# Cached keys, values and decays gathered in runs of rows, in a decoder step with attention, GLA and experts

**Profile.** How to read it: one execution, slowest core, us unless ns; L and a number is a source line. 1 busy time by engine, 2 the same in 40 slices (tenths; PEclk the granted TensorE clock), 3 DMA queues, 4 the chain that set the end, 5 groups by cost and what they waited for, 6 DMA issues and landing times.

```text
span 1245.7 us, 15292 instructions
## 1 busy us (share of the span) xinstructions
PE 1163.0 (93%) x6044; PEld 583.8 (47%) x6044; DVE 328.1 (26%) x685; ACT 176.0 (14%) x348; POOL 48.2 (4%) x95
## 2 busy tenths in 40 slices
PE   7999999999999999898989989998998988899997
PEld 4788756688543443434343435344242424243333
DVE  3289975323221020111101111111021011103123
ACT  3133232200211100200020011002000200020102
POOL 1032122100000000000000000000000000000000
PEclk9999999999999999999999998999999999999999
DMA  9998999999799999999999999999999999999995
GB/s 341 358 370 312 377 355 372 405 406 369 295 406 429 428 427 427 429 429 428 428 429 418 428 427 404 429 428 428 426 428 428 428 429 428 429 428 428 421 417 207
DMA packets 72700, 500.76 MB, mean 402 GB/s; under 512 B 9049, under 2 KB 11171, under 8 KB 43836
## 3 DMA queue, kind: packets, MB, share of 16 engines
q1 hardware_dynamic: 65840, 478.38, 93.2%
q0 software_dynamic: 6576, 21.42, 4.8%
q10 hardware_dynamic: 220, 0.09, 0.0%
HBM read 496.48 MB, written 3.38 MB: 401 GB/s over the span
## 4 chain that ended last, share of the span: by engine, by line
PE 69%; DMA 24%; DVE 2%; ACT 2%; issue 1%; SPq 1%; DVEq 0%
PE ps L1083 23%; DMA ring<-in_w_d 16%; PE ps L520 12%; PE ps L1170 11%; DMA early<-in_w_d 8%; PE ps L1267 4%; PE ps L1024 4%; PE ps L425 3%; PE ps L869 2%; PE ps L934 2%; PE ps L967 2%; PE ps L477 1%; SPq L2548 1%; ACT oT L1583 1%; PE ps L1040 1%
## 5 line engine op out<-in xcount | busy, mean ns | idle before, releaser
L1083 PE MATMUL ps<-ring,zone 128*64 128x512 f32 x1488 | 414.2, 593 | 6.6 <-DMA ring<-in_w_gu 2.8
L1170 PE MATMUL ps<-ring,oT 128*64 128x512 f32 x784 | 237.5, 617 | 31.3 <-DMA ring<-in_w_d 18.2
L1083 PEld LDWEIGHTS ps<-ring,zone 128*64 128x64 f32 x1488 | 132.4, 137 | 221.6 <-issue 218.1
L520 PE MATMUL ps<-early,ring 128*128 128x264 f32 x640 | 150.7, 392 | 2.3 <-DVE early L1748 1.4
L2211 DVE TENSOR_SCALAR zone<-ps 128x1024 f32<-128x1024 f32 x14 | 17.1, 1224 | 477.8 <-PE ps L1083 455.4
L1170 PEld LDWEIGHTS ps<-ring,oT 128*64 128x64 f32 x784 | 72.8, 142 | 148.5 <-issue 125.2
L520 PEld LDWEIGHTS ps<-early,ring 128*128 128x128 f32 x640 | 120.5, 192 | 31.2 <-issue 8.9
L1083 PE MATMUL ps<-zone 128*64 128x512 f32 x284 | 114.8, 593 | 0.0
L1083 PE MATMUL ps<-early,zone 128*64 128x512 f32 x240 | 98.8, 593 | 0.0
L1560 ACT ACTIVATE ps<-zone 128x1024 f32<-128x1024 f32 x14 | 14.4, 1027 | 450.9 <-DVE zone L2211 450.9
L1083 PEld LDWEIGHTS ps<-zone 128*64 128x64 f32 x284 | 35.4, 137 | 75.0 <-issue 74.1
(11 more groups left out here) (405 smaller groups left out, 957.5 us busy)
## 6 DMA issues: line engine op xcount, KB each, us to landing
ring<-in_w_gu SPq DMA_DIRECT2D x93, 2048.0 KB, 26.9
ring<-in_w_d SPq DMA_DIRECT2D x45, 2048.0 KB, 22.2
zone<-in_w_gu SPq DMA_DIRECT2D x16, 2048.0 KB, 25.3
early<-in_w_gu SPq DMA_DIRECT2D x15, 2048.0 KB, 31.2
ring<-in_w_ada SPq DMA_DIRECT2D x12, 2048.0 KB, 12.3
ring<-in_w_in SPq DMA_DIRECT2D x18, 1024.0 KB, 11.5
early<-in_w_d SPq DMA_DIRECT2D x8, 2048.0 KB, 24.3
zone<-in_w_d SPq DMA_DIRECT2D x7, 2048.0 KB, 19.6
```

The lines of the kernel that those rows point to most:

```text
L520: ins = pe.matmul(bank[0:width, 0:T], w[:, k, c0:c0 + width], hT[:, k, :], start=(k == 0), stop=(k == KT - 1))
L1083: ins = pe.matmul(ps[64 * j:64 * j + CAP, c, :], xg[:, k, 2 * par + j, :], rows, start=False, stop=(k == KT - 1), skip_group_check=True)
L1170: ins = pe.matmul(ps[64 * j:64 * j + CAP, 4 + c, :], hidT[:, k, j * CAP:(j + 1) * CAP], w[j][:, kk, c * 512:(c + 1) * 512], start=(k == 0) ...
```

**Timings so far.**

| what | value |
|---|---|
| time, median of 3 (lowest to highest) | 1247.42 us (1243.9 to 1248.2) |
| the profiled execution, its span | 1247.54 us, 1245.7 us |
| PE busy | 1163.0 us, 93% |
| DVE busy | 328.1 us, 26% |
| POOL busy | 48.2 us, 4% |
| DMA, mean over the span | 402 GB/s |
| packets | 72700, of them 9049 under 512 B |
| PE busy, 0 to 40 us | 31.04 us |
| PE busy, 160 to 180 and 180 to 200 us | 18.12 us and 17.88 us |

**Task.**

```
k_past = cache_k[layer][page_table].reshape(db, n_pages * PAGE_SIZE, H_A, DH_A)
v_past = cache_v[layer][page_table].reshape(db, n_pages * PAGE_SIZE, H_A, DH_A)
f_past = cache_logf[layer][page_table].reshape(db, n_pages * PAGE_SIZE, H_A)
...
suffix = lax.cumsum(lp, axis=1, reverse=True) - lp      # lp = logf_past
ck = jnp.concatenate([-suffix, cum_new], axis=1)
...
s = einsum(q, k) * scale + cq - ck ; p = softmax(s) ; o = einsum(p, v)
```

**Patch.** A partition now takes 8 consecutive rows of one page (16 partitions to a page: partition p holds rows 8(p mod 16) to 8(p mod 16)+7 of page p/16), so one indirect transfer of GpSimd fetches the keys of a sample, in 128 runs of 16 KB. The values come in two gathers an item, of runs of 8 KB, and the decays in eight gathers of 128 runs of 256 B each. The numbers of the runs are worked out on the chip from the page table by a small matmul. All gathers are issued by GpSimd; SyncE issues none. The keys of samples 0 and 1 are issued one behind the other after the key matrix has landed. The values are used in pairs of items. The suffix sums run along the eight rows of a partition on VectorE, and one matmul of 64 columns adds what lies in later partitions.

```diff
+RUN = PAGES * PAGE // P
...
             turn_tokens(range(6, KT))
+            pe.wait_ge(sig("row_numbers"), 3)
+            pe.wait_ge(sig("page_rows"), 1)
+            bank = vector_bank()
+            vector_filled(pe.matmul(bank[:, 0:NS], page_of_row, pages_f, start=True, stop=True), "rows_at")
...
-            pe.wait_ge(sig("lf_rows"), 16)
-            bank = vector_bank()
-            for h in range(HA):
-                ins = transpose(bank[:, h * 64:(h + 1) * 64], lf_rows[:, h:h + HA * (PAGE - 1) + 1:HA])
-            vector_filled(ins, "past_lf")
...
-            vector_filled(pe.matmul(bank[:, :], ones[:, :], past_lf.rearrange("p a b -> p (a b)"),
-                                    start=True, stop=True), "page_sums")
...
-            vector_filled(pe.matmul(bank[:, :], after[:, :], past_lf.rearrange("p a b -> p (a b)"),
-                                    start=True, stop=True), "in_page_suffix")
+            vector_filled(pe.matmul(bank[:, 0:HA * NS], after[:, :], lf_total, start=True, stop=True), "later_rows")
...
             def cached_values(i):
-                item, group = f"V{i}", i // 4
-                arrived(pe, item)
-                pe.wait_ge(*second_half_landed(item))
...
+                items, group = (f"V{i}", f"V{i + 1}"), i // 4
+                for item in items:
+                    arrived(pe, item)
...
-                if s == 6:
-                    cached_values(1)
...
-                elif s in (5, 7, 8):
-                    cached_values(s - 5)
+                elif s in (6, 8):
+                    cached_values(s - 6)
...
-                cached_values(4 + i)
-            cached_values(6)
+                if i == 0:
+                    cached_values(4)
...
-            cached_values(7)
+            cached_values(6)
...
-                elif item[0] in "KV":
...
-                    load_pages(sp, item, 0, landed[s], freed[earlier])
...
+            pool.wait_ge(sig("page_rows"), 3)
+            for b in range(NS):
+                gather_rows(lf_rows[:, b * RUN * HA:(b + 1) * RUN * HA], lf_runs, rows_at[:, b:b + 1], sig("lf_rows"))
+
+            def load_keys(b):
+                s, _ = landing[f"K{b}"]
+                pool.wait_ge(*freed[slot_before(f"K{b}")])
+                gather_rows(ring[:, s, :], k_runs, rows_at[:, b:b + 1], gathered(f"K{b}")[0])
+
+            def load_values(i):
+                s, _ = landing[f"V{i}"]
+                samples, half = values_in(f"V{i}")
+                pool.wait_ge(*freed[slot_before(f"V{i}")])
+                for n, b in enumerate(samples):
+                    gather_rows(ring[:, s, n * 2048:(n + 1) * 2048], v_runs, half_rows_at[:, half, b:b + 1],
+                                gathered(f"V{i}")[0])
 
             arrived(pool, "ka")
-            second_half("K0")
+            load_keys(0)
+            load_keys(1)
```

More of the change, by code:

```diff
@@ L121, in decoder_step @@
         w_alpha_sb = sb("w_alpha_sb", [48, 256])
-        pages_row = sb("pages_row", [1, NS * PAGES], I32)
-        pages_col = sb("pages_col", [NS * PAGES, 1], I32)
+        pages_sb = sb("pages_sb", [PAGES, NS], I32)
+        row_no = sb("row_no", [P, 1])
+        rows_at = sb("rows_at", [P, NS], I32)
+        half_rows_at = sb("half_rows_at", [P, 2, NS], I32)
         modT = sb("modT", [P, 48, 9])
@@ L170, in decoder_step @@
         gbT = part(zone, ALLP, 8448, KT, T)
-        past_lf = tok[:, 0, 0:512].rearrange("p (a j) -> p a j", j=PAGES)
+        past_bias = tok[:, 0, 0:512].rearrange("p (a j) -> p a j", j=PAGES)
         past_suffix = tok[:, 0, 512:1024].rearrange("p (a j) -> p a j", j=PAGES)
@@ L205, in decoder_step @@
         vb_rows = rows_512[0:NS, :]
-        lf_rows = gla_S[0:NS * PAGES, :, :, :].rearrange("p a b c -> p (a b c)")
+        lf_rows = gla_S[:, :, :, :].rearrange("p a b c -> p (a b c)")[:, 0:NS * RUN * HA]
+        page_of_row = part(attn_flat, slice(0, PAGES), 1024, P)
         xg = part(zone, ALLP, 2112, KT, 4, CAP)
@@ L261, in decoder_step @@
         q_shift = dec_max[:, 0:36].rearrange("p (i c) -> p i c", c=9)
+        lf_total = dec_top
         dec_diag = tiny(HA * NS, HA * NS)
+        pages_f = dec_diag[0:PAGES, 0:NS]
         dec_inv = tiny(P, HA, NS)
@@ L329, in decoder_step @@
             s = SLOT_OF[item]
-            slot_count[s] += 16 * (PAGES // 2 if item[0] in "KV" else 2 if item in WIN else 1)
+            slot_count[s] += 0 if item[0] in "KV" else 16 * (2 if item in WIN else 1)
             landing[item] = (s, slot_count[s])
@@ L342, in arrived @@
         def arrived(eng, item):
-            eng.wait_ge(landed[landing[item][0]], landing[item][1])
+            eng.wait_ge(*(gathered(item) if item[0] in "KV" else (landed[landing[item][0]], landing[item][1])))
         def gate_up_done(n, first, gone):
@@ L360, in expert_load, with gathered, values_in @@
             return q * 24 + at_, slot, (q * 3 + (at_ // PLACES + 1)) * 16 + slot_count[slot]
-        def page_of(item, n):
-            i = int(item[1:])
[L365 to L383, removed]
+        def gathered(item):
+            s, _ = landing[item]
+            before_ = [other for other in ITEMS[:ITEMS.index(item) + 1] if other[0] in "KV" and landing[other][0] == s]
+            return sig(f"gathered{s}"), sum(16 if other[0] == "K" else 32 for other in before_)
+        def values_in(item):
+            i = int(item[1:])
+            return [4 * (i // 4) + 2 * (i % 2) + n for n in range(2)], (i % 4) // 2
         block = ctx.enter_context(nc.Block())
@@ L416, in _, with release @@
             used = [0]
-            def release(ins, item):
+            def release(ins, *items):
                 ins.then_inc(items_used, 1)
                 used[0] += 1
-                freed[item] = (items_used, used[0])
+                for item in items:
+                    freed[item] = (items_used, used[0])
             def transpose(out, in_):
@@ L629, in _ @@
             to_tokens("k", kT, 2)
+            tiles("fqk", 256, "kb", [1])
             pe.wait_ge(sig("tri"), 5)
-            from_vector("past_lf")
+            pe.wait_ge(sig("lf_total"), 1)
             bank = vector_bank()
-            vector_filled(pe.matmul(bank[:, :], ones[:, :], past_lf.rearrange("p a b -> p (a b)"),
-                                    start=True, stop=True), "page_sums")
-            tiles("fqk", 256, "kb", [1])
-            bank = vector_bank()
-            vector_filled(pe.matmul(bank[:, :], after[:, :], past_lf.rearrange("p a b -> p (a b)"),
-                                    start=True, stop=True), "in_page_suffix")
+            vector_filled(pe.matmul(bank[:, 0:HA * NS], after[:, :], lf_total, start=True, stop=True), "later_rows")
             to_tokens("v", vT, 0)
@@ L703, in cached_values @@
             def cached_values(i):
-                item, group = f"V{i}", i // 4
-                arrived(pe, item)
-                pe.wait_ge(*second_half_landed(item))
[L707 to L713, removed]
+                items, group = (f"V{i}", f"V{i + 1}"), i // 4
+                for item in items:
+                    arrived(pe, item)
+                v = [slot_ap(item).rearrange("p (n j c) -> p n j c", n=2, c=WA) for item in items]
+                for j in range(RUN // 2):
+                    for n in range(4):
+                        samples, half = values_in(items[n // 2])
+                        b, at_ = samples[n % 2], half * RUN // 2 + j
+                        ins = pe.matmul(ps[32 * n:32 * n + HA, 5 + group, :], dec_scores[:, b:HA * NS:NS, at_],
+                                        v[n // 2][:, n % 2, j, :], start=(at_ == 0), stop=(at_ == RUN - 1),
+                                        skip_group_check=True)
+                release(ins, *items)
             def turn_values(group):
@@ L1331, in _ @@
             dma(c_rows[1:9, :], c_sample, "c_rows")
+            with nc.allow_non_contiguous_dma(reason="64 page numbers"):
+                dma(pages_sb[:, :], page_table.rearrange("b j -> j b"), "pages")
             vectors = {"b_ada": b_ada, "g_mix": g_mix, "g_ffn": g_ffn, "g_gla": g_gla, "b_alpha": b_alpha}
@@ L1338, in _ @@
                 dma(vec_rows[r0 // 2:(r0 + n) // 2, :], src, "vec_rows")
-            dma(pages_row[:, :], page_table.rearrange("b (a j) -> a (b j)", a=1), "pages")
-            dma(pages_col[:, :], page_table.rearrange("b (j a) -> (b j) a", a=1), "pages")
             dma(w_alpha_sb[32:48, :], w_alpha[0], "small_loads")
@@ L1707, in _ @@
             take_tokens(range(4, 6))
+            dve.wait_ge(sig("pages"), 16)
+            dve.wait_ge(sig("row_numbers"), 1)
+            V.tensor_scalar(pages_f, pages_sb[:, :], row_no[0:PAGES, 0:1], float(P // PAGES), ALU.subtract, ALU.mult)\
+                .then_inc(sig("page_rows"), 1)
             dve.wait_ge(sig("ssq"), 3)
@@ L1718, in _ @@
             take_tokens(range(6, KT))
+            bank = take("rows_at")
```

(50 more changed lines are left out.)

**Outcome.** The kernel now needs 0.59% more time.

The changed kernel took 1254.66 us (median of 9 runs, 1251.85 to 1257.71), the kernel before 1247.73 us (9 runs of the same sessions). The ratio is 1.0059, 95% interval 1.0046 to 1.0073, so the change costs about 1247.7 x 0.0059 = 7.4 us. The ratio is worked out over all runs and not from the two medians, which differ by 6.9 us; costs in us are given by the ratios here, unless it is said otherwise.

A forecast was written before the change was run, and what follows sets the result against it. The matrix engine and, later, the transfers were taken to bound the kernel. Decay work gave 2.4 us less, up to 1 us lost to paired values, taken as 1.5 us less: 1247.4 - 1.5 = 1245.9 us, range 1239.5 to 1253.5 us.

The forecast's parts named there:

- The end moves with the work of TensorE ahead of the experts: Before the experts, 300 to 320 us: PE has no idle time, so its work there sets the end; no size given.
- data which land earlier buy nothing: Cached keys and values ahead of the experts: landing earlier gains nothing by itself; no size given.
- Three operations on the decays leave the chain, 2.4 us: Cached decays: a turning, 1.02 us, and two 512-column matmuls, 0.86 us each, leave; less 0.36 us for new matmuls.
- The price of the two new matmuls, 0.36 us: Decays: the added matmuls of 64 and 8 columns together cost 0.36 us at most.
- The values used in pairs cost up to 1 us: Head loop: 3.56 us pieces shift 1.8 us of filling work between steps, losing up to 1 us of the gain.
- The strongest way to slower is starved products: Value products: two later pairs each wait a landing of 8.1 us, 5 us covered, giving 1252.1 us; slower chance 0.16.
- The short packets of decays may delay the early weights: Early weights: 1024 short packets of decays might delay them, adding to the 1252.1 us slower case; no size given.

**Why the prediction was wrong.**

The kernel became 7.4 us slower; 1.5 us less was forecast. The main cause is that the products with the cached values were taken out of time in which TensorE waits anyway, in the head loop of the prompt's attention, and put where it is the engine that everybody waits for. With that move alone, and the code of no transfer touched, the old kernel had a ratio of 1.0054 (1.0039 to 1.0069; medians 1252.12 and 1246.44 us), and its head loop grew from 44.7 to 49.9 us. With the products put back into the waits, the changed kernel came down from a ratio of 1.0059 to 1.0034 (1.0021 to 1.0047), and its head loop from 51.0 to 45.3 us. The times price the move at 6.7 us and at 3.1 us, each with some 2 us to either side (an estimate from the intervals), so they do not tell more than the 5.2 and 5.7 us of the head loop. The second cause is the row of eight indirect gathers for the decays: with one direct transfer of as many bytes in their place as well, which leaves out the page table, the ratio was 0.9999 (0.9984 to 1.0013), 4.4 us less, where the trace shows 2.5 us at the start. With both undone the kernel is as fast as the old one.

- **The end moves with the work of TensorE ahead of the experts: held.** The experts started 8.3 us later (336.50 against 328.18 us) and the span was 8.7 us longer; from 400 to 1200 us the rate was 426 GB/s in both kernels. That data which land earlier buy nothing was not tried: a gather of values took 10.1 us to land, no less than a transfer before. With 10700 packets fewer, nothing was gained.
- **Three operations on the decays leave the chain, 2.4 us: held, nearly.** The lag behind the old kernel fell from 2.5 us at the first projection to 0.5 us at 123 us, so 2.0 us came back. The price of the two new matmuls, 0.36 us, was read from a row of two records which are one matmul of 64 columns, not two; the error did no harm, as the new ones took 0.17 us and 0.22 us, the latter ahead of the first projection.
- **The values used in pairs cost up to 1 us: this is the step that failed.** It was worked out as 1.8 us of filling work moved from one step of the loop to another. In fact three of the four places that held an item's products lost them, and both pairs came to stand in the chain of waits, with 5.15 and 3.56 us of it. The head loop went from 44.7 to 51.0 us. Idle times of 2.23 and 3.21 us stood open, and behind them the granted clock was 0.55 on the average from 172 to 182 us, so that the first pair took 5.2 us instead of 3.6 us. The lines to see it were in the old trace: it has two of the products at 168.63 and 171.98 us, followed by an idle time of 1.88 us that VectorE ended, and its chain of waits runs over VectorE and ScalarE from 166.42 to 175.77 us. Whoever reads that knows that both were free where they stood. Behind the loop the pairs did gain: 1.0 us came back, as the third pair fills a wait for VectorE.
- **The strongest way to slower is starved products: the wrong mechanism.** The values landed in 10.1 us (1 MB each) instead of 8.1 us (256 KB each) at the median, but no product in the head loop waited for one.
- **The short packets of decays may delay the early weights: the place was right, the mechanism not.** The weights came in time. What was late was TensorE's own work, or its semaphore: ScalarE took the first modulation rows at 24.02 us, 2.65 us after their matmuls' records ended, while GpSimd issued the gathers. With the gathers moved to 44 us the first projection started at 23.84 us instead of 26.36 us, and a stretch of TensorE at 52.29 us was held up instead; with only one outstanding at a time, and the products put back, it started at 24.13 us instead of 26.93 us. This term was given no price in the sum.

What stays open: by what mechanism a row of indirect gathers holds TensorE up. The stretch from the end of the head loop to the next projection took 5.8 us in the two kernels without the gathers (the old one, and the old one with its products moved) and 8.3 to 8.8 us in all six with them, where six gathers of values are issued one behind the other. No run took those gathers away, so that they are the cause is argued there, and not shown. With the products put back and the decays loaded directly the kernel only equals the old one, though it keeps the 2.0 us on the decays, and these 2.5 to 3 us are of the size of what is missing.

**What to carry to other kernels.**

Before work is moved or merged, look at what its engine does just before and just after it in the timeline: work that stands in front of a wait is free as long as it is shorter than the wait, and behind the wait it costs its whole length and perhaps a slow clock too. A change of transfers that has to regroup the work on the data should be tried as two edits, so that the regrouping is seen by itself. And eight small indirect gathers are not as cheap as their bytes: one direct transfer of as many bytes, 256 KB, was worth 4.4 us here, though it cannot follow a page table.

**What the runs showed of the hardware.**

- Rows of indirect gathers, one every 1.25 us, go along with hold-ups of TensorE that no wait explains: the engine that waited for a group of matmuls went on only some 2.6 us after the modelled end of their records, at 21 us and at 200 us, and TensorE's own instructions stopped for 1.13 us at 202 us. At the start the hold-ups followed the gathers when these were moved and were absent when they were spaced out or replaced by one direct transfer. In the kernel before, with direct transfers of GpSimd at 192 to 199 us, none is seen at 200 us.
- Keys and values in runs of 16 and 8 KB instead of 2 KB did not raise the rate in the stage that reads them: from 40 to 200 us it went from 351 to 340 GB/s, while the DMA share went from 0.99 to 0.89. TensorE was busy for 156 and 153 of these 160 us and bounds the stage, so this does not tell what the longer runs could do. The Trainium skill, in DMA: Bandwidth & Descriptors, section Issuing engines are not separate DMA queues, says that transfers run on the same 16 engines whoever issues them, and that several issuers save only the time of issuing; the trace agrees so far as this, that with all gathers on GpSimd its busy time was 46.3 us against 48.2 us and no value product of the head loop was late.
- A gather of 32 KB of decays in runs of 256 B mostly took some 5 us from issue to landing beside the other transfers; eight of them, one at a time, took 40 us.
